# Two key positions per matmul in the compression, one exponential for eight heads, and weight splits that run ahead across the compressors

**Profiler page.** One profiled execution on the slowest core, in us unless ns is written; L12 is line 12 of the kernel. 1 busy time (PEld: TensorE's weight loads), 2 busy tenths in 40 slices (PEclk: granted clock), 3 DMA queues, 4 the chain that ended last, 5 costly groups with the idle time before them and its releaser, 6 DMA issues.

```text
span 2230.1 us, 34099 instructions
## 1 busy us (share of the span) xinstructions
PE 2202.4 (99%) x13650; PEld 1898.7 (85%) x13662; DVE 1552.2 (70%) x2163; ACT 1109.6 (50%) x1719; POOL 199.0 (9%) x191
## 2 busy tenths in 40 slices
PE   8999999999999999999999999999999999999998
PEld 7888888888888888888889988888888888998887
DVE  5777845676864775777787777567656787777764
ACT  4745434555543544445454554455444546355443
POOL 0010200001210110000004001011100000310110
PEclk9999999999999999999999999999999999999999
DMA  7445665445555755554535465565556544454554
GB/s 238 142 140 179 192 200 180 160 133 170 189 190 187 248 190 189 183 184 153 171 105 170 170 210 189 195 236 190 189 173 200 165 159 141 132 204 179 187 191 133
DMA packets 109245, 397.72 MB, mean 178 GB/s; under 512 B 12384, under 2 KB 12528, under 8 KB 108832
## 3 DMA queue, kind: packets, MB, share of 16 engines
q1 hardware_dynamic: 104256, 377.01, 51.4%
q0 software_dynamic: 4832, 18.53, 2.6%
HBM read 395.00 MB, written 1.05 MB: 178 GB/s over the span
## 4 chain that ended last, share of the span: by engine, by line
PE 96%; DVE 2%; ACT 1%; issue 0%; DMA 0%; DVEq 0%; SPq 0%; ACTq 0%
PE psum L449 43%; PE psum L601 28%; PE psum L600 15%; PE psum L816 2%; PE psum L961 2%; PE psum L938 1%; PE psum L896 1%; PE psum L925 1%; PE psum L2041 1%; DVE w_low L406 1%; PE psum L1317 0%; ACT attn_p L1101 0%; DVE x L678 0%; DMA ring<-in_weights 0%; PE psum L1331 0%
## 5 line engine op out<-in xcount | busy, mean ns | idle before, releaser
L406 DVE TENSOR_TENSOR w_low<-ring,w_high 128x1024 fp32r<-128x1024 f32 x704 | 858.9, 1232 | 329.8 <-ACT w_high L403 327.6
L403 ACT ACTIVATE w_high<-ring 128x1024 fp32r<-128x1024 f32 x704 | 735.0, 1056 | 504.5 <-DMA ring<-in_weights 500.4
L601 PE MATMUL psum<-xT,w_high 128*128 128x512 f32 x2784 | 975.5, 394 | 0.0
L600 PE MATMUL psum<-xT,w_low 128*128 128x256 f32 x2784 | 789.2, 283 | 0.0
L601 PEld LDWEIGHTS psum<-xT,w_high 128*128 128x128 f32 x2784 | 521.8, 187 | 117.0 <-issue 1.0
L600 PEld LDWEIGHTS psum<-xT,w_low 128*128 128x128 f32 x2784 | 526.1, 189 | 3.6 <-issue 1.1
L449 PE MATMUL psum<-w_high,hidden 128*128 128x512 f32 x1216 | 376.6, 390 | 0.0
L449 PEld LDWEIGHTS psum<-w_high,hidden 128*128 128x128 f32 x1216 | 228.3, 188 | 47.0
L449 PE MATMUL psum<-w_low,hidden 128*128 128x512 f32 x608 | 236.6, 389 | 0.0
L449 PE MATMUL psum<-w_high,xT 128*128 128x512 f32 (+2 forms) x640 | 191.5, 382 | 4.4 <-DVE xT L775 1.5
L449 PE MATMUL psum<-rounded_pages,w_high 128*128 128x256 f32 x896 | 165.5, 286 | 0.0
(11 more groups left out here) (238 smaller groups left out, 2084.6 us busy)
## 6 DMA issues: line engine op xcount, KB each, us to landing
ring<-in_weights SPq DMA_DIRECT2D x706, 512.0 KB, 3.5
pages<-in_affine POOLq DMA_DIRECT2D x16, 512.0 KB, 5.9
ring<-in_weights SPq DMA_DIRECT2D x8, 440.0 KB, 3.2
pages<-in_gains POOLq DMA_DIRECT2D x4, 512.0 KB, 4.9
pages<-in_mem POOLq DMA_DIRECT2D x2, 1024.0 KB, 5.4
pages<-in_bias POOLq DMA_DIRECT2D x2, 988.0 KB, 11.2
ring<-in_weights SPq DMA_DIRECT2D x4, 384.0 KB, 3.2
pages<-in_rows POOLq DMA_DIRECT2D x2, 512.0 KB, 6.3
```

The lines of the kernel that those rows point to most:

```text
L403: eng.activation(high, raw, ACT.Copy).then_inc(self.flag("w_rounded").sem, 1)
L406: eng.tensor_tensor(self.w_low[:, piece % SLOTS, 0:width], raw, high.bitcast(F32), ALU.subtract).then_inc(self.flag("w_split").sem, 1)
L600: pe.matmul(out[:, 0:SEQ], low, self.xT_high[:, k, :], start=(k == 0), stop=False, skip_group_check=True)
L601: m = pe.matmul(out, high, self.xT[:, k, :, :].rearrange("p x s -> p (x s)"), start=False, stop=(k == kn - 1), skip_group_check=True)
```

**Timings so far.**

| | us |
|---|---|
| median of 3 runs | 2235.56 (2233.43 to 2236.56) |
| the profiled execution | 2231.85 |
| its span, first to last instruction | 2230.1 |
| TensorE busy | 2202.4 (99%) |
| VectorE busy | 1552.2 (70%) |
| ScalarE busy | 1109.6 (50%) |
| DMA, mean over the span | 178 GB/s |

**Reference program.**

```python
n_cmp = (S - CMP_BLOCK) // CMP_STRIDE + 1
cmp_idx = cmp_start[:, None] + jnp.arange(CMP_BLOCK)[None, :]
k_cmp = jnp.einsum('bnlgd,lde->bnge', k_c[:, cmp_idx] + pe_k[:, None, :], wcmp_k)
v_cmp = jnp.einsum('bnlgd,lde->bnge', v_c[:, cmp_idx] + pe_v[:, None, :], wcmp_v)
...
s = jnp.einsum('btghd,bngd->bghtn', qi, k_cmp).astype(jnp.float32) * scale
p_cmp = jnp.where(valid, jax.nn.softmax(jnp.where(valid, s, NEG_INF), axis=-1), 0.0)
o_cmp = jnp.einsum('bghtn,bngd->btghd', p_cmp.astype(v_cmp.dtype), v_cmp)
```

**Change tried.**

1. **Weights of the compression.** One piece for the keys and one for the values, instead of two each. Rows 0 to 63 hold positions 0 to 15 and rows 64 to 127 hold positions 16 to 31. Nothing is stored twice.
2. **Products of the compression.** `wins` is laid out so that the two halves of the positions lie in the two row halves. One matmul takes a stationary 128x15 and a moving 128x64 and covers two positions. Keys and values of both groups go to four row ranges of one PSUM bank (`compressed`), which are four column groups of 32 of the array. The four are issued in turn. There are 64 matmuls in a layer instead of 128, all ahead of gates 19 and 20.
3. **Windows.** The addition of the position code on VectorE has 8 instructions of 64 partitions instead of 4 of 128, as it moves features between row halves.
4. **Exponentials.** For the attention to compressed keys VectorE subtracts the maximum from the scores (into `attn_p`), ScalarE does one exponential of 128x128 in place, and VectorE sums it up for the eight heads, ahead of the copy of the turned weights.
5. **Splits.** `gate_split` has no cap any more: from gate 14 on the piece of gate n plus 5 lies behind the compressors.

```diff
             for key, name in (("cmpk", "nsa_wcmp_k_2"), ("cmpv", "nsa_wcmp_v_2")):
-                for half in range(2):
-                    s.add((key, half), name, 0, span(PIECE * half, PIECE))
+                s.add((key, 0), name, 0, span(0, PIECE))
...
-            if a.get("sink") is None:
+            if a["all_heads"]:
+
+                if u >= 2:
+                    dve.wait_ge(*self.flag("p_turned").at(l, u - 1))
+                less = self.attn_p[:, u % 2, 0:len(heads) * w].rearrange("p (h w) -> p h w", w=w)
+                dve.tensor_tensor(less, src, self.spread(self.mx[:, t, hs], w), ALU.subtract
+                                  ).then_inc(*self.flag("max_ready").one())
+            elif a.get("sink") is None:
...
+            if a["all_heads"]:
+
+                dve.wait_ge(*self.flag("p_ready").at(l, u + 1))
+                p = self.attn_p[:, u % 2, 0:len(heads) * w].rearrange("p (h w) -> p h w", w=w)
+                dve.tensor_reduce(self.all_heads_sums[:, t, :], p, AX, ALU.add).then_inc(*self.flag("dve_step").one())
             dve.wait_ge(*self.flag("p_turned").at(l, u + 1))
...
+        if a["all_heads"]:
+
+            p = self.attn_p[:, u % 2, 0:len(heads) * w]
+            act.activation(p, p, ACT.Exp, scale=a["scale"]).then_inc(*self.flag("p_ready").one())
+            return
...
-    wins = c.page(10).rearrange("p (x l n) -> p x l n", x=2, n=16)
+    wins = c.page(10).rearrange("p (x g l n) -> p x g l n", x=2, g=2, n=16)
...
+    def compressed(x, g):
+        row = 32 * (2 * x + g)
+        return c.psum[row:row + 15, 6, 0:HD]
...
-            for x, key in enumerate(("cmpk", "cmpv")):
-                w = compressors[x]
-                for i in range(32):
+            for i in range(16):
+                for x in range(2):
                     for g in range(2):
-                        m = pe.matmul(c.psum[0:15, 6 + g, x * HD:(x + 1) * HD],
-                                      wins[HD * g:HD * (g + 1), x, i, 0:15],
-                                      w[i // 16][HD * g:HD * (g + 1), i % 16 * HD:(i % 16 + 1) * HD],
-                                      start=(i == 0), stop=(i == 31))
-                    if i == 15:
-                        c.used(l, stream, (key, 0), m)
-                m.then_inc(*c.flag("compressed").one())
-                c.used(l, stream, (key, 1), m, c.flag("compressed").last(l))
-                if x == 0:
-                    gates(19, 20)
+                        m = pe.matmul(compressed(x, g), wins[:, x, g, i, 0:15],
+                                      compressors[x][:, i * HD:(i + 1) * HD], start=(i == 0), stop=(i == 15))
+            m.then_inc(*c.flag("compressed").one())
+            for key in ("cmpk", "cmpv"):
+                c.used(l, stream, (key, 0), m, c.flag("compressed").last(l))
+            gates(19, 20)
...
-    def gate_split(n, after_compressors=False):
-
-
-        ahead = c.piece_after["gate", n] + AHEAD
-        if n < GATES_MLA and not after_compressors:
-            ahead = min(ahead, c.piece_after["gate", GATES_MLA - 1])
-        return ahead
+    def gate_split(n):
+
+
+        return c.piece_after["gate", n] + AHEAD
...
-                        dve.tensor_tensor(wins[:, x, 16 * a:16 * a + 16, 0:15].rearrange("p b n -> p n b"),
-                                          rows[:, a:a + 15, :], c.over_heads(pe_cols, 15), ALU.add
-                                          ).then_inc(*c.flag("blocks_ready").one())
+                        for g in range(2):
+                            own = slice(HD * g, HD * (g + 1))
+                            dve.tensor_tensor(wins[HD * a:HD * (a + 1), x, g, :, 0:15].rearrange("p b n -> p n b"),
+                                              rows[own, a:a + 15, :], c.over_heads(pe_cols[own, :], 15), ALU.add
+                                              ).then_inc(*c.flag("blocks_ready").one())
```

More of the change, by code:

```diff
@@ L1096, in exponentials @@
         act.wait_ge(*self.flag("max_ready").at(l, u + 1))
+        if a["all_heads"]:
+            p = self.attn_p[:, u % 2, 0:len(heads) * w]
+            act.activation(p, p, ACT.Exp, scale=a["scale"]).then_inc(*self.flag("p_ready").one())
+            return
         if u >= 2:
             act.wait_ge(*self.flag("p_turned").at(l, u - 1))
-        sums = self.all_heads_sums if a["all_heads"] else self.rsum
+        sums = self.rsum
         for i, h in enumerate(heads):
@@ L2029, in _ @@
             gates(18)
-            pe.wait_ge(*c.flag("blocks_ready").at(l, 4))
-            compressors = [[c.weight(pe, l, stream, (key, half)) for half in range(2)] for key in ("cmpk", "cmpv")]
+            pe.wait_ge(*c.flag("blocks_ready").at(l, 8))
+            compressors = [c.weight(pe, l, stream, (key, 0)) for key in ("cmpk", "cmpv")]
             pe.wait_ge(*c.flag("n_roped").at(l, 2))
@@ L2270, in _ @@
             split(c.piece_after["gate", GATES_MLA - 1] + 2)
-            split(gate_split(GATES_MLA - 1, True))
+            split(gate_split(GATES_MLA - 1))
             for n in (19, 20):
@@ L2654, in _ @@
                 c.part_out(dve, l, "dve", f"oc{i}", 4 + i, *(x[:, 2 * i:2 * i + 2, :] for x in oc_parts))
-            split(gate_split(GATES_MLA - 1, True))
+            split(gate_split(GATES_MLA - 1))
             for n in (19, 20):
                 c.halves_added(dve, l, banks, ("gate", n), c.wide[:, n, :])
-            dve.wait_ge(*c.flag("compressed").at(l, 2))
+            dve.wait_ge(*c.flag("compressed").at(l, 1))
             for g in range(2):
-                dve.tensor_copy(c.kcmp[0:15, g * HD:(g + 1) * HD], c.psum[0:15, 6 + g, 0:HD]).then_inc(*step.one())
-                dve.tensor_copy(c.vcmp[0:15, g * HD:(g + 1) * HD], c.psum[0:15, 6 + g, HD:P]).then_inc(*step.one())
+                for x, dst in enumerate((c.kcmp, c.vcmp)):
+                    dve.tensor_copy(dst[0:15, g * HD:(g + 1) * HD], compressed(x, g)).then_inc(*step.one())
             c.rotate(dve, l, heads(c.kcmp[0:15, :]), 2, HD, c.rope_cmp[:, :, :], tmp[:, 2, 0:P], tmp[:, 3, 0:P],
@@ L2917 @@
          'drained3': 47,
-         'dve_step': 150,
+         'dve_step': 152,
          'act_step': 8,
@@ L2953 @@
          'mk_ready': 2,
-         'blocks_ready': 4,
-         'compressed': 2,
+         'blocks_ready': 8,
+         'compressed': 1,
          'cmp_roped': 1,
@@ L2974, in lay_out @@
         w = np.asarray(inputs[name])
-        w = w.transpose(0, 2, 1, 3).reshape(DEPTH, HD, 32 * HD)
-        cmp[name] = np.concatenate([w, w], axis=1)
+        w = w.reshape(DEPTH, 2, 16, HD, HD).transpose(0, 1, 3, 2, 4)
+        cmp[name] = w.reshape(DEPTH, 2 * HD, 16 * HD)
     chunks = [[] for _ in stream.widths]
```

**Forecast.** TensorE was taken as the bound (96% of the chain). Per layer -5.8 - 1.8 + 0.7 + 2.8 + 6.5 + 2.5 = +4.9 us, doubled +9.8 on 2231.85 gives 2241.7, plus 3.7 to the median: 2245.4, range 2238 to 2252.

**Outcome.** The edit cost 0.72% of the run time.

| | us |
|---|---|
| before, median of 4 runs | 2234.49 (2233.0 to 2236.56) |
| after, median of 4 runs | 2249.68 (2248.86 to 2250.06) |
| ratio | 1.0072, 95% interval 1.006 to 1.0083 |
| the profiled execution after, its span | 2249.67, 2247.9 |

The kernel became slower, as forecast, and the median lies inside the range, 4.3 us above the forecast. The sum behind the forecast is further off than that: it was made against the profiled execution of before, which was 3.7 us faster than its median. By the medians of the table the change costs 15.2 us, and profile against profile 17.8 us (spans of 2247.9 and 2230.1), where the sum says 9.8.

What follows compares the result with a forecast made beforehand.

Steps and rivals of the forecast that it cites:

- compression, at full clock: TensorE's compression matmuls: 7.90 us a layer become 2.1 with column groups side by side, a gain of 5.8 (0.6 to 6.1).
- windows: wait before u3: mla loop: VectorE 1.7 us late at the maximum of u3, less 1.0 slack, delays TensorE 0.7 us (0 to 0.7).
- clock behind it: After the 6.5 us wait for the turned output, TensorE's clock halves for some 5 us, losing 2.5 us a layer (0 to 4.4).
- wait before u5: mla loop: gate 19's piece, issued only after gate 14, makes TensorE wait 2.8 us before turning u5.
- wait before the turned output: End of mla attention: a piece issued only after gate 17 delays VectorE's close, so TensorE waits 6.5 us.
- outside it: Compressed attention: TensorE's two waits for exponentials go, a gain of 1.8 us a layer (1.6 to 1.8).
- the two waits of the splits: TensorE's waits before u5 (2.8 us) and the turned output (6.5 us); landing time moves both together by -0.6 to +3.
- the price of the windows: Four VectorE instructions on half the partitions cost 0.84 to 1.68 us in each of two steps; 1.68 taken.
- where the clock falls: Only behind the 6.5 us wait; the kernel's end showed the fall 5.4 us after TensorE's last matmul.
- The splits hold nobody up: Rival: pieces 19 to 23 are released or land before VectorE's splits; -6.9 us a layer, 2221.8; 8%, plus 4% for a part.
- The clock does not fall: Rival: TensorE's clock stays up despite the 6.5 us idle; +2.4 us a layer, 2240.4 us; 15%.
- Column groups one after another: Rival: the compression's column groups do not overlap; 5.2 us more a layer, 2255.8 us; 8%.

Runs made afterwards that it cites:

- run 1: Changed kernel with the cap of `gate_split` back, so nothing behind the compressors is split before the mla attention is over: 2231.63 us, ratio 0.9981 to the kernel before.
- run 6: run 1 with all four products of the compression in one column group, side by side in the bank's columns: 2237.38 us, ratio 1.0001 to the kernel before.
- run 5: Changed kernel with splits in the mla loop allowed only two pieces behind the compressors (gates 19 and 20): 2238.94 us, ratio 1.0011 to the kernel before.
- run 3: Kernel before with only its windows in 8 instructions of 64 partitions, in place, halves alternating: 2242.52 us, ratio 1.0029.
- run 9: run 3 with the half as the outer loop, so two instructions on the same rows stand together: 2240.35 us in a single execution.
- run 7: run 1 with the eight window instructions moved from VectorE to GpSimd: 2223.19 us, ratio 0.9939 to the kernel before.
- run 2: Kernel before with only part 4, the one exponential for eight heads: 2231.2 us, ratio 0.9979.
- run 4: Changed kernel with matmuls of no use added, 12 before the turn of u5 and 28 before the turned output: 2247.03 us, ratio 1.0052 to the kernel before.
- run 10: Changed kernel, without the cap, with its windows moved to GpSimd: 2244.96 us, ratio 1.0051 to the kernel before.
- run 8: run 7 with the pieces of gates 19 and 20 split as soon as the mla attention is closed: 2220.68 us, ratio 0.993 to the kernel before.
- run 11: run 8 with GpSimd's 1 MB load of the memory input held until `cmp_roped` is written: 2215.07 us, ratio 0.9918 to the kernel before.

**Why the prediction was right in direction and off in size.**

The terms of one layer, as forecast and as the rows of the changed kernel give them, first layer:

| term | forecast | measured |
|---|---|---|
| compression, at full clock | -5.8 | -5.9 (1.98 for 7.90 us; the 1.98 are run 1's) |
| windows: wait before u3 | +0.7 | +2.13 |
| clock behind it | none | +1.55 |
| wait before u5 | +2.8 | +3.13 |
| clock behind it | none | +1.6 |
| wait before the turned output | +6.5 | +6.65 |
| clock behind it | +2.5 | +2.57 |
| sum, in the stretch | +6.7 | +11.7 (stretch: +11.4) |
| outside it | -1.8 | -2.5 (scatters by 2) |

**Right: the compression.** It comes as one block of 128 records. Under the slow clock they take 3.50 us, which is 27.3 ns each; at full clock 1.98 us in the second layer of run 1, 15.5 ns, near the 2.1 us taken. Run 6 shows the other side, 57 ns in one column group. The rule of the Trainium skill that I weighed against it (a weight load overlaps running matmuls only where the row group differs) would make the gain 0.6 us a layer. The measurement goes against it: all four column groups share all rows and are 3.7 times as fast as one.

**Right: the two waits of the splits.** Place, releaser and size are as forecast (2.8 and 6.5 against 3.13 and 6.65), and the row of ScalarE idle for a transfer stands in front of both. Runs 1 and 5 tie each to its pieces. (The 0.85 us taken for the maximum of u5 is 0.92 by its rows, 1068.73 to 1069.65 in the earlier trace rows; that changes nothing.)

**Wrong: the price of the windows,** taken as the upper of two bounds, 1.68 us for four. Four take 2.4 us, outside both bounds. I bounded by the elements of each instruction and by the spacing of two that work on the same rows. I had no row for two that do not, and took the old spacing over as an upper bound. With 2.4 - 0.84 = 1.55 us in each of two steps VectorE is 3.1 us late, less 1.0 of slack: 2.1 us, the wait measured. So the reckoning of the slack was right and its one input was wrong. Runs 3 and 9 show it.

**Wrong: where the clock falls,** put at the long wait alone. I dated the fall by the end of the kernel, 5.4 us after the last matmul, and concluded that nothing shorter would do it. In this kernel it fell behind 2.1, 3.1 and 6.7 us alike, 1.75, 2.8 and 4.9 us after TensorE's last matmul. The first fall lies in this half microsecond, of which two thirds are still at full speed:

```profile
1064.00:1064.50 0.50, 0.00 (x0) 0.00 (x0) 0.50 (x2) 0.50 (x4) 0.00 (x0) 0.83 0.00 0
```

The clock terms of u3 and u5 are the 3.1 us a layer that are missing from the sum, and with the windows' 1.4 they make up 4.6 of the 5.0 us. The end of the kernel shows one fall, which is one sample of how long TensorE can idle, and no lower bound. Even at that place it moves from kernel to kernel: 5.3 us after the last matmul in the kernel before, 3.1 in run 7. The size of a fall behind the long wait (2.5 for 2.57) was right.

**The result's nearness is partly luck.** The sum was 8 us short against the profiled execution. The 3.7 us by which that execution was faster than its median were added to the forecast, while the profiled execution of the changed kernel took just its median (2249.67 and 2249.68). That brought the forecast to within 4.3 us.

**The rivals.** "The splits hold nobody up" would need waits below 6.9 us in a layer; they are 9.8. "The clock does not fall" is refuted by the three windows. "Column groups one after another" would need 7.3 us for the compression at full clock; it takes 1.98 (run 1), and 7.32 only when run 6 puts it in one column group. The choice that decided the sign, to read where a piece can be issued from the ring and follow VectorE's queue to the close, held.

**What the change could have been.** The exponential pays by itself (run 2). The compression pays only once its windows are off VectorE (run 7), as run 1 is no faster than run 2. The split of the pieces behind the compressors costs 18 to 20 us (run 1), the windows on VectorE another 8.4 to 9.4 (run 7 against run 1). Without both, and with two splits and one load moved, the kernel takes 0.9918 of the time before.

**What to carry to other kernels.**

A request that runs ahead in a ring is only ahead if its slot is free; if not, an engine that works in order stands before a transfer with everything queued behind it, so follow that queue to the instruction that the bottleneck needs. Of an instruction that is cut in two, price not only the halves but also whether the next one starts on the same rows. And add the terms in the order in which they lie: what is gained ahead of a wait that ends with a transfer goes into that wait, as run 4 and the first layer of run 10 show.

**What the runs showed of the hardware.**

- **TensorE's clock after short idle times.** In the stretches and behind the two compressed units, the granted clock did not fall behind twelve waits of 1.4 to 1.9 us, and did behind one of 1.8 (run 1, second layer). Of fourteen waits of 2.0 to 2.15 us it fell behind nine; runs 1, 3 and 5 have the five others. It fell behind 2.37 us of "issue" in run 5. Behind 2.98 and 3.13 us it fell, behind 2.85 in run 10 it did not, behind 4.05 and over 6 it did. The fall need not come within the wait: in run 4 it came 1.3 us after TensorE had gone on behind u3 in the second layer, so the turn right behind the wait still took 0.66 us. A fall costs 1.5 to 2.9 us. So a wait of 2 us can cost 3.6.
- **VectorE on alternating halves.** 0.60 us from start to start for 64 partitions x 240 elements on alternating row halves, 0.42 on the same rows, and 0.42 also for 128 partitions: half the partitions save nothing.
- **Four column groups.** Matmuls of 64 columns with a load of 15 in four column groups over all rows: 15.5 ns a record, so 31 ns for a matmul of two records; in one column group 57 and 114 ns. The rule on weight loads in the Trainium skill ("TensorE: Matmul & The Clock Gate", "The mechanism") is not borne out by this, as said above.
- **A hole in dense small matmuls.** After 125 of 128 records at 15.8 ns TensorE stood for 1.5 to 2.4 us with nothing waited for, in the first layer of runs 1, 5, 7 and 8. The kernel before and runs 2, 3 and 9 have it too, 0.37 to 1.23 us after 124 records at 29 ns. It is absent where the records came at 57 ns (run 6), where the 1 MB load was over before the compression (the changed kernel, run 4 at full clock, run 10), and where the load was moved behind it (run 11). Each hole ends 2.2 to 2.5 us after a transfer of instructions starts. Why this transfer comes late was not tested beyond run 11.
